# First attention: one value product for a pair of heads of the same group, with the scaling moved to GpSimd

## The diff under test

Pairs are made of neighbouring heads of one group, so both heads meet the same keys and values (the bias, the sinks and the weights' columns are laid out for that on the host, and the logits use `kst[(j + 1) // 4]`). The hi and lo parts of a group's values stand side by side as one 128-column weight `VS`. A key block takes two passes, one with `PT_hi` and one with `PT_lo`, over up to 512 columns: two blocks of queries by two heads. The upper 64 rows of the result are the products with the values' hi part, the lower 64 those with the lo part. ScalarE copies the lower rows out of PSUM (`low`), VectorE adds them to the upper rows, and GpSimd multiplies by `RB`. This goes by four quarters per pair instead of two halves. GpSimd also spreads the inverse sums (`wide`), which ScalarE did.

```diff
-    vz = pair("vz", [8, 192], O_V + 32 * KB, O_V + 38 * KB)
+    VS = at("VS", [2, 8, P], O_V + 32 * KB, F32R)
+    s_low = [at(f"slow{i}", [512], O_V + (40 + 2 * i) * KB) for i in range(2)]
...
+    def evict_step(j, s):
+
+        return (j - 1, 3) if s == 1 else (j, s // 2 - 1) if s % 2 else None
...
     def swa_pool(pool):
+        def wide(j):
+            pool.wait_ge(*sw.dve("inverse", j))
+            if j:
+                pool.wait_ge(*sw.pe("row", j - 1, 1))
+            pool.e.tensor_copy(r_wide[:].rearrange("p n (h d) -> p (n h) d", h=2),
+                               rden.unsqueeze(2).to_broadcast([P, 16, 64])).then_inc(*sw.pool.one("wide", j))
+
+        def scale(j, m):
+            raw, c = out_of(j, m // 2)[0], slice(256 * (m % 2), 256 * (m % 2) + 256)
+            pool.wait_ge(*sw.dve("out", j, m))
+            pool.wait_ge(*sw.act("row", j, m // 2))
+            pool.e.tensor_tensor(raw[:, c], raw[:, c], RB[:, 256 * m:256 * m + 256], ALU.mult).then_inc(
+                *sw.pool.one("out", j, m))
...
         def split(j, i):
             raw, hi, _ = out_of(j, i)
-            act.wait_ge(*sw.dve("out", j, i))
+            act.wait_ge(*sw.pool("out", j, 2 * i + 1))
...
+        def lower(j, m):
+            act.wait_ge(*sw.pe("times_v", j, 2 * m + 1))
+            if j or m > 1:
+                act.wait_ge(*sw.dve("out", *O_BLOCKS[4 * j + m - 2]))
+            act.e.activation(s_low[m % 2][rows_of(0), :], bank(B_O[m % 2])[rows_of(1), :], ACT.Copy).then_inc(
+                *sw.act.one("low", j, m))
...
-                if now and s == rows_at(j)[0] - 1:
-                    act.wait_ge(*sw.dve("inverse", j))
-                    if j:
-                        act.wait_ge(*sw.pe("row", j - 1, 1))
-                    act.e.activation(r_wide[:].rearrange("p n (h d) -> p (n h) d", h=2),
-                                     rden.unsqueeze(2).to_broadcast([P, 16, 64]),
-                                     ACT.Copy).then_inc(*sw.act.one("wide", j))
+                if evict_step(j, s) in O_BLOCKS:
+                    lower(*evict_step(j, s))
...
-        def out(j, i):
-            dve.wait_ge(*sw.pe("times_v", j, 3 + 4 * i))
-            dve.wait_ge(*sw.act("row", j, i))
+        def out(j, m):
+            i, x = m // 2, bank(B_O[m % 2]).rearrange("p (n h q) -> p n h q", n=2, h=2)
+            y = s_low[m % 2][:].rearrange("p (n h q) -> p n h q", n=2, h=2)
+            raw = out_of(j, i)[0][:, 256 * (m % 2):256 * (m % 2) + 256].rearrange("p (n q) -> p n q", n=2)
+            dve.wait_ge(*sw.act("low", j, m))
...
-            dve.e.tensor_tensor(out_of(j, i)[0], bank(B_O[i]), RB[:, half(i)],
-                                ALU.mult).then_inc(*sw.dve.one("out", j, i))
+            for h in range(2):
+                o = dve.e.tensor_tensor(raw[rows_of(h)], x[rows_of(0), :, h, :], y[rows_of(0), :, h, :], ALU.add)
+            o.then_inc(*sw.dve.one("out", j, m))
...
-                    pe.wait_ge(*sw.act("wide", j))
+                    pe.wait_ge(*sw.pool("wide", j))
...
-        if j and kb == 0:
-            pe.wait_ge(*sw.dve("out", j - 1, 0))
-        if j and kb == 3:
-            pe.wait_ge(*sw.dve("out", j - 1, 1))
-        spans = ((0, 256),) if kb not in (3, 7) else ((0, 128), (128, 256)) if kb == 3 else ((0, 128),)
-        for h in range(2):
-            for c0, c1 in spans:
-                q0 = kb * P + c0
-                o = psum[:, B_O[q0 // 512], q0 % 512:q0 % 512 + c1 - c0]
-                m = mm3(pe.e, o, [vz[x][:, kb, 64 * h:64 * h + 128] for x in range(2)],
-                        [PT[u % 3][x][:, 256 * h + c0:256 * h + c1] for x in range(2)],
-                        (kb, c0, h) in ((0, 0, 0), (3, 128, 0)), (kb, c0, h) in ((3, 0, 1), (7, 0, 1)), True)
-        m.then_inc(*sw.pe.one("times_v", j, kb))
+        if (kb == 0 or kb % 2) and kb < 7:
+            before = 4 * j + (kb + 1) // 2 - 2
+            if before >= 0:
+                pe.wait_ge(*sw.dve("out", *O_BLOCKS[before]))
+        v, p, m = VS[:, j // 4, kb, :], PT[u % 3], kb // 2
+        for x in range(2):
+            if kb % 2 == 0:
+                o = pe.e.matmul(bank(B_O[m % 2]), v, p[x][:], start=(kb, x) == (0, 0), stop=False,
+                                skip_group_check=True)
+                continue
+            o = pe.e.matmul(bank(B_O[m % 2], 256, 512), v, p[x][:, 0:256], start=False, stop=x == 1,
+                            skip_group_check=True)
+            if kb < 7:
+                o = pe.e.matmul(bank(B_O[1 - m % 2], 0, 256), v, p[x][:, 256:512], start=x == 0, stop=False,
+                                skip_group_check=True)
+        o.then_inc(*sw.pe.one("times_v", j, kb))
```

More of the change, by code:

```diff
@@ L550, in in_dve @@
         dve.e.memset(f(zeros[:]), 0.0).then_inc(*si.dve.one("zeros"))
-        zeros_beside_v(dve)
         make_lo(dve, T_K)
@@ L630, in _program @@
     spill_in = [Loads(sem(f"os_in{i}")) for i in range(3)]
-    sw = Stage(sem, "swa", pool=False)
+    sw = Stage(sem, "swa")
     def mx(j, n, h):
@@ L654, in rows_at @@
         return (3, 4) if j == 7 else (2, 3)
+    def evict_step(j, s):
+        return (j - 1, 3) if s == 1 else (j, s // 2 - 1) if s % 2 else None
+    O_BLOCKS = [(j, m) for j in range(8) for m in range(4)]
     T_Q = [tile("w_q", j, ("q", j)) for j in range(8)]
@@ L659, in _program @@
                 ("q", 0, 1, 0), ("q", 0, 1, 1))
-    sw.dve.plan(("vz0", 0), ("vz0", 1), ("nsink",), ("kl", 0, 0), ("kl", 1, 1), ("qr", 0, 0), ("kl", 0, 1),
+    sw.dve.plan(("nsink",), ("kl", 0, 0), ("kl", 1, 1), ("qr", 0, 0), ("kl", 0, 1),
                 ("q", 0, 0, 0), ("q", 0, 0, 1), ("qr", 0, 1), ("q", 0, 1, 0), ("q", 0, 1, 1))
@@ L682, in _program @@
                 sw.dve.plan(("vl", 0), ("vl", 1))
-            if now and s == rows_at(j)[0] - 1:
-                sw.act.plan(("wide", j))
+            if evict_step(j, s) in O_BLOCKS:
+                sw.act.plan(("low", *evict_step(j, s)))
             if exps_at(j, s):
@@ L717, in _program @@
                 sw.dve.plan(("sum", j), ("inverse", j))
-            if s == 1 and j > 0:
-                sw.dve.plan(("out", j - 1, 1))
+            if evict_step(j, s) in O_BLOCKS:
+                sw.dve.plan(("out", *evict_step(j, s)))
             if s == 3 and j > 0:
                 sw.dve.plan(("split", j - 1, 1))
-            if s == 5 and now:
-                sw.dve.plan(("out", j, 0))
             if s == 7 and now:
                 sw.dve.plan(("split", j, 0))
+    for j in range(9):
+        if j < 8:
+            sw.pool.plan(("wide", j))
+        if j:
+            sw.pool.plan(("out", j - 1, 3))
+        if j < 8:
+            sw.pool.plan(*[("out", j, m) for m in range(3)])
     for j in range(8):
@@ L753, in v_blocks @@
         src = bank(B_T[i]).rearrange("p (n h d) -> p n h d", n=4, h=2)
-        return src, vz[x][:, 4 * i:4 * i + 4, :].rearrange("p n (a d) -> p n a d", d=64)[:, :, 0:3:2, :]
+        return src, VS[:].rearrange("p h n c -> p n h c")[:, 4 * i:4 * i + 4, :, 64 * x:64 * x + 64]
     def turned(j, kb, ap):
-        return ap.rearrange("p (h q) -> p h q", h=2)[:, :, 0:256 if kb < 7 else 128]
+        return ap[:, 0:512 if kb < 7 else 256]
     def swa_pool(pool):
+        def wide(j):
+            pool.wait_ge(*sw.dve("inverse", j))
+            if j:
+                pool.wait_ge(*sw.pe("row", j - 1, 1))
[7 more added lines that the diff above has]
+                *sw.pool.one("out", j, m))
         for z in range(2):
@@ L763, in swa_pool @@
             pool.e.dma_start(bS[z][:], A["bias"][z]).then_inc(bias_in[z].sem, 16)
-        for j in range(-1, 6):
+        for j in range(-1, 9):
+            if 0 <= j < 8:
+                wide(j)
             if j > 0:
+                scale(j - 1, 3)
+            if j == 6:
+                pool.wait_ge(*sw.pe("q", 7, 1))
+                for i in range(2):
+                    pool.wait_ge(*spill_out[i].at(10))
+                for k in range(5):
+                    reload(pool, k)
+            if j == 7:
+                for i in range(2):
+                    pool.wait_ge(*sw.pe("turn", 6, 7))
+                    pool.e.dma_start(X[:, 2 * i:2 * i + 2, :], A["xT"][:, 2 * i:2 * i + 2, :]).then_inc(xr_in[i].sem, 16)
+                for i in range(2):
+                    pool.wait_ge(*spill_out[i].at(12))
+                reload(pool, 5)
+            if 0 <= j < 8:
+                scale(j, 0)
+            if 0 < j < 7:
                 pool.wait_ge(*sw.dve("split", j - 1, 1))
                 spill(pool, j - 1, 1)
-            if j >= 0:
-                pool.wait_ge(*sw.dve("split", j, 0))
-                spill(pool, j, 0)
+            if 0 <= j < 8:
+                scale(j, 1)
             if j + 3 < 8:
@@ L773, in swa_pool @@
                 pool.e.dma_start(bS[(j + 3) % 2][:], A["bias"][j + 3]).then_inc(bias_in[(j + 3) % 2].sem, 16)
[L774 to L786, removed]
+            if 0 <= j < 8:
+                scale(j, 2)
+            if 0 <= j < 6:
```

(29 more changed lines are left out.)

## What the kernel has to compute

```python
q = q.reshape(B_, nb, BLOCK, KV, G, HD)          # KV = 2 groups, G = 8 heads each
kb, vb = with_prev(k), with_prev(v)              # previous block beside the own one
s = jnp.einsum('bnqkgd,bnskd->bnkgqs', q, kb).astype(jnp.float32) * (HD ** -0.5)
logits = jnp.where(mask[None, :, None, None], s + bias, NEG)
m = jnp.maximum(jnp.max(logits, axis=-1, keepdims=True), sink)
p = jnp.exp(logits - m)
probs = p / (jnp.sum(p, axis=-1, keepdims=True) + jnp.exp(sink - m))
o = jnp.einsum('bnkgqs,bnskd->bnqkgd', probs.astype(vb.dtype), vb)
return o.reshape(B_, T, SWA_HEADS * HD) @ w_o
```

## Where the time went without the edit

| | |
|---|---|
| time, median of 3 | 2140.07 us |
| the profiled execution | 2137.59 us, span 2135.3 us |
| TensorE busy | 2096.7 us (98% of the span) |
| VectorE busy | 1649.7 us (77%) |
| ScalarE busy | 1134.4 us (53%) |
| GpSimd busy | 192.1 us (9%) |
| granted TensorE clock, mean | 0.996 of full speed |
| chain that ended last | TensorE 88%, VectorE 7%, ScalarE 3%, DMA 1% |

### Profiler output for the unedited kernel

One profiled execution on the slowest core, in us unless ns is written; L12 is line 12 of the kernel. 1 busy time (PEld: TensorE's weight loads), 2 busy tenths in 40 slices (PEclk: granted clock), 3 DMA queues, 4 the chain that ended last, 5 costly groups with the idle time before them and its releaser, 6 DMA issues.

```text
span 2135.3 us, 28166 instructions
## 1 busy us (share of the span) xinstructions
PE 2096.7 (98%) x10916; PEld 1765.4 (83%) x10916; DVE 1649.7 (77%) x2603; ACT 1134.4 (53%) x1770; POOL 192.1 (9%) x274
## 2 busy tenths in 40 slices
PE   9999999999999999999999999999999999899997
PEld 7899888888888888888888988888888877688885
DVE  7777658998887997897564264688888866799997
ACT  6777535444444433554432242677777325588885
POOL 0000200000001000000111042000000101111112
PEclk9999999999999999999999999999999999999999
DMA  4122812655559998752453112000001714999997
GB/s 157 50 70 60 296 69 94 210 181 186 183 202 396 395 346 304 230 200 43 148 178 108 46 50 86 10 1 1 1 11 48 293 50 182 345 383 384 384 384 251
DMA packets 114998, 374.55 MB, mean 175 GB/s; under 512 B 13440, under 2 KB 13728, under 8 KB 113200
## 3 DMA queue, kind: packets, MB, share of 16 engines
q1 hardware_dynamic: 86544, 273.00, 34.9%
q0 software_dynamic: 27168, 95.56, 13.5%
q10 hardware_dynamic: 1152, 4.19, 0.5%
HBM read 303.48 MB, written 69.21 MB: 175 GB/s over the span
## 4 chain that ended last, share of the span: by engine, by line
PE 88%; DVE 7%; ACT 3%; DMA 1%; issue 1%; POOLq 0%; SPq 0%; POOL 0%; ACTq 0%
PE psum L99 26%; PE psum L100 26%; PE psum L101 26%; PE psum L3310 3%; PE psum L3323 2%; PE psum L1072 1%; ACT MP_hi L3407 1%; DVE small L3452 1%; DVE MP_lo L3497 1%; PE psum L1041 1%; ACT PB L3379 1%; PE psum L4346 1%; DVE idx L3968 1%; DVE w_lo L286 1%; DVE cur L3971 1%; DVE vals L3966 1%
## 5 line engine op out<-in xcount | busy, mean ns | idle before, releaser
L277 ACT ACTIVATE w_hi<-rawe 128x1024 fp32r<-128x1024 f32 x210 | 216.5, 1056 | 149.1 <-DVE rawe L1797 71.9
L99 PE MATMUL psum<-U_hi,w_hi 128*128 128x512 f32 x688 | 273.0, 397 | 0.5 <-DVE U_lo L560 0.3
L286 DVE TENSOR_TENSOR w_lo<-rawe,w_hi 128x1024 fp32r<-128x1024 f32 x210 | 248.5, 1221 | 31.5 <-ACT w_hi L277 30.8
L100 PE MATMUL psum<-U_lo,w_hi 128*128 128x512 f32 x688 | 268.7, 391 | 0.0
L101 PE MATMUL psum<-U_hi,w_lo 128*128 128x512 f32 x688 | 268.5, 390 | 0.0
L286 DVE TENSOR_TENSOR w_lo<-raw,w_hi 128x1024 fp32r<-128x1024 f32 (+2 forms) x167 | 189.5, 1142 | 81.2 <-ACT w_hi L277 81.1
L277 ACT ACTIVATE w_hi<-raw 128x1024 fp32r<-128x1024 f32 (+3 forms) x168 | 164.3, 984 | 79.0 <-PE psum L101 40.3
L99 PE MATMUL psum<-B_hi,w_hi 128*128 128x512 f32 x448 | 175.5, 392 | 0.9 <-ACT cbuf L1513 0.9
L99 PE MATMUL psum<-w_hi 128*128 128x512 f32 x448 | 175.0, 391 | 0.0
L101 PE MATMUL psum<-B_hi,w_lo 128*128 128x512 f32 x448 | 174.5, 390 | 0.0
L100 PE MATMUL psum<-B_lo,w_hi 128*128 128x512 f32 x448 | 174.5, 389 | 0.0
(11 more groups left out here) (569 smaller groups left out, 5093.0 us busy)
## 6 DMA issues: line engine op xcount, KB each, us to landing
rawe<-in_w_e SPq DMA_DIRECT2D x112, 512.0 KB, 18.0
rawe<-in_w_dn SPq DMA_DIRECT2D x70, 512.0 KB, 6.1
rawx<-in_w_e SPq DMA_DIRECT2D x56, 512.0 KB, 18.6
rawe<-ta SPq DMA_DIRECT2D x43, 512.0 KB, 6.9
ta<-cbuf SPq DMA_DIRECT2D x64, 256.0 KB, 2.5
raw<-in_w_dn SPq DMA_DIRECT2D x26, 512.0 KB, 6.2
ta<-rg SPq DMA_DIRECT2D x48, 256.0 KB, 2.0
raw<-in_w_e SPq DMA_DIRECT2D x24, 512.0 KB, 17.8
```

Of the source, the lines that this page charges most:

```text
L99: e.matmul(o, l[0], r[0], start=first, stop=False, skip_group_check=skip)
L100: e.matmul(o, l[0], r[1], start=False, stop=False, skip_group_check=skip)
L277: act.e.activation(hi, src, ACT.Copy).then_inc(w_hi, 1)
L286: dve.e.tensor_tensor(lo, src, f(hi), ALU.subtract).then_inc(w_lo, 1)
```

## On the chip

Change in run time: +0.88%.

The change makes the kernel slower: 2158.9 us (2155.11 to 2161.39) against 2139.48 us for the kernel before in the same session, a ratio of 1.0088 with a 95% interval of 1.0073 to 1.0103. That is about 19 us.

What follows compares the result with a forecast made beforehand. The prediction took TensorE to bound the attention: 3.0 us saved a pair, about 1.2 us given back to waits, so six pairs at 1.8 us make 11 us. It predicted 2129 us, range 2119 to 2139.

Steps and rivals of the forecast that it cites:

- TensorE saves 3.0 us a pair: Attention's value products: 54 passes (6.5 us a pair) become 8 of 512 and 14 of 256 columns (3.5 us).
- VectorE gets about 21 us of work in a pair, ScalarE 19.7: Attention, per pair: VectorE loses two products, gains eight adds (94% of new period); ScalarE loses the spread, gains four copies.
- About 1.2 us a pair is given back to waits: Attention, per pair: waits from VectorE's uneven load and the spread's little slack on GpSimd take back about 1.2 us.
- GpSimd's spread of the inverse sums: Attention: 1024 columns on GpSimd estimated at 2 to 3.5 us, between VectorE's inverse and TensorE's transposes two steps later.
- The named way to the slower side: Attention: spread over 4 us; its chain stops TensorE over 3 us every pair, ending about 2146 us; slower had chance 0.07.
- All stages behind only start earlier: Stages after the attention: all are TensorE-bound and only start earlier.
- half-height adds: Attention on VectorE: eight adds a pair of half the rows, estimated at 0.35 to 0.4 us each.

## Looking back

### Why the prediction was wrong

The forecast was 11 us faster, 2129 us; the kernel became 19 us slower. The main cause: in each of the first six pairs of heads TensorE stopped twice, 3.63 us in all in the pair below, until VectorE's adds freed a bank of PSUM, the memory TensorE writes its results to. The adds stood in VectorE's queue behind query subtractions whose results TensorE reads only three steps later; one in four of these was stretched by GpSimd. With only those subtractions moved behind the adds, the kernel took 2141.9 us in place of 2158.9.

The account of one pair on TensorE, from the starts of its matmuls, waits taken out and summed by themselves:

| us in a pair | before | after |
|---|---|---|
| value products | 6.85 | 4.18 |
| transposes of the exponentials | 2.62 | 3.11 |
| query projection, logits, spread sums | 15.88 | 16.03 |
| wait for the adds | 0 | 3.63 |
| wait for the query weights' low part | 0 | 0.93 |
| sum | 25.35 | 27.88 |

The transposes are 30 in both columns. The 0.49 us that they gain lie right ahead of the two stops, where the next matmul, after taking out the idle time, starts 0.27 us behind the last transpose in place of 0.03: that time belongs to the stops too.

From pair to pair (by the first transpose of the spread sums) the kernel after falls behind by 2.5 us in the first five, by another 1.5 us in two of these, and by 1.9 us in the sixth, 17.6 us in all.

- **"TensorE saves 3.0 us a pair": right in kind, a little large.** The value products fell from 54 to 22 passes and by 6.85 - 4.18 = 2.67 us. What the forecast left out is the first pass behind each of the eight groups of transposes: the next one started after 0.32 us in place of 0.23 for 512 columns, and after 0.20 in place of 0.12 for 256.
- **"VectorE gets about 21 us of work in a pair, ScalarE 19.7": too low.** They had 22.46 and 20.42. Without arithmetic on GpSimd VectorE had 21.19, so its own share of the estimate was good; the 1.27 us on top came from the other engine.
- **"About 1.2 us a pair is given back to waits": this is the step that failed.** It was 3.63 + 0.93 = 4.56 us, and 5.05 us with the time behind the last transposes. That took the whole saving and 2.5 us more. Two things were missed. The first is how short the hand-over of a PSUM bank became. Before, a half of a pair lay in a bank and had three or four steps between VectorE's product and the next use. With quarters, what the adds of step 1, 3 or 5 free is wanted by TensorE in the step right after (that of step 7 two steps on). In steps 1 and 5 the query subtractions stand ahead of the adds, and there it stopped; in steps 3 and 7, where they don't, TensorE didn't stop for the adds. A sum of busy times (VectorE at 94% of the period) could not show that: the order within a step decided it.
- **The second is what GpSimd does to VectorE.** The forecast put GpSimd's spread of the inverse sums at 2 to 3.5 us and watched whether it would be ready in time for the transposes that read it; it took 1.04 to 1.56 us, and those never waited. The spread slowed VectorE instead. Beside it one of the two query subtractions took 1.42 us in place of 0.69, and the subtraction for the weights' low part took 1.76 us beside a scaling product in place of 1.22. With the spread back on ScalarE and all else left, the kernel took 2151.2 us; with no arithmetic on GpSimd at all (the scaling left out) 2145.0 us. The subtraction for the weights' low part before the change, and beside the scaling after it, with the instruction that runs ahead of it:

```profile
L286 DVE TENSOR_TENSOR w_lo<-raw,w_hi 128x1024 fp32r<-128x1024 f32 x8 | 9.8, 1222 | 0.0
```

```profile
117.60 0.69 DVE L949 TENSOR_TENSOR O_lo<-Oraw,O_hi 128x512 fp32r<-128x512 f32 x1
118.21 1.76 DVE L286 TENSOR_TENSOR w_lo<-raw,w_hi 128x1024 fp32r<-128x1024 f32 x1
```

```profile
117.66 1.23 POOL L782 TENSOR_TENSOR Oraw<-Oraw,RB 128x256 f32<-128x256 f32 x1 [1.09 <-DVE Oraw L943]
```

- **The named way to the slower side had the right engine and the wrong path.** It had a spread of over 4 us on GpSimd hold up TensorE through the transposes and end at 2146 us. Those transposes stood idle for 0.0 us; GpSimd's harm went through VectorE.
- **The clock took a further part.** In a pair of 29.41 us the granted clock was 0.94 of full speed on average: after a stop of 2.21 us eight logit passes took 1.51 us, where the same eight took 1.03 in the next pair at 2.4 GHz, and the projection's 512-column passes came every 0.43 us in place of 0.23 while the granted clock was 0.50, that is 1.2 GHz. That pair was 1.53 us longer than the next, which had a stop of the same length ahead of it and kept its clock. Two pairs ran so, about 3 of the 19 us. With the spread alone back on ScalarE the pairs took 27.15 us each and the clock stayed at full speed in them. Why it fell in one pair and not in the next, these runs don't show.
- **"All stages behind only start earlier" holds with the sign turned.** The MLP's first work on its buffer `cbuf` comes 17.8 us later (355.4 in place of 337.6 us) and its last begins 17.8 us later too (664.5, 646.7); the span ends 19.7 us later. What the attention lost was handed on nearly as it was; the last 1.9 us come behind this stage, and no run isolates them.
- **Where the gain would have been.** With queries last and no arithmetic on GpSimd (the scaling left out, which a whole kernel would still have to pay for) the kernel took 2134.7 us, a pair 24.75 us: 2.67 us fewer in the value products, but 1.18 us of waits, and 0.7 us behind the last transposes in three places of a pair where the next weight load waited. With the weights' low part moved ahead as well the waits only changed place (1.03 us) and the time stayed, 2133.7 us. VectorE then ran without a pause for 7.5 us where two pairs meet: what moves ahead there delays something else.

### What to carry to other kernels

When a change cuts a result into smaller pieces that share the same two buffers, count the steps between the last write, the eviction and the next use of each buffer, and look at what stands ahead of the eviction in its engine's queue: an engine that is 80% busy can still stop the bottleneck in every round. Put what frees a buffer ahead of what is needed later. Before moving work to GpSimd, look for VectorE instructions with two operands in SBUF beside it, and charge their stretch to VectorE.

### What the runs showed of the hardware

Which VectorE instructions GpSimd slows went by their operands here, and by which of the two started first. The durations of one query subtraction over the whole run (two inputs in SBUF, the on-chip memory that VectorE and GpSimd both read) and of GpSimd's spread, each as least, median and greatest ns, in the kernel after:

```profile
L929 DVE TENSOR_TENSOR q<-qr,q x32: 678/687/1416, 42.7 to 238.7; 64x512 fp32r<-64x512 f32 x32
```

```profile
L775 POOL COPY r_wide<-small x8: 1037/1552/1556, 66.4 to 257.0; 128x1024 f32<-128x1024 f32 x8
```

Both lose: the copy takes 1.04 us in the two pairs where no query subtraction runs beside it and 1.55 in the six others, and in each of these six it is the second of the two subtractions that takes 1.41 to 1.42 us; the first, which starts just ahead of the copy, keeps its 0.69. With the scaling it is the same: the subtraction `O_lo` (two inputs in SBUF) that starts 0.06 us ahead of a scaling product takes its 0.69 us, the product then takes 1.23 us in place of 0.74, and the subtraction behind it, for the weights' low part, 1.76 in place of 1.22.

The instructions of VectorE that read one operand from PSUM kept their time: `PT_lo` of 512 columns took 688 ns on average after the change and 689 before it, and the 13 of 56 that ran beside GpSimd's arithmetic 686. One of them, and the scaling product that runs beside it:

```profile
126.52 0.69 DVE L984 TENSOR_TENSOR PT_lo<-psum,PT_hi 128x512 fp32r<-128x512 f32 x1
```

```profile
126.57 0.74 POOL L782 TENSOR_TENSOR Oraw<-Oraw,RB 128x256 f32<-128x256 f32 x1 [2.11 <-DVE Oraw L943]
```

This is what the Trainium skill states on the page "SBUF — State Buffer", section "Who interferes with whom": a VectorE instruction with two SBUF inputs contends with a GpSimd instruction that reads SBUF, one with at most one SBUF input outside the two-port modes doesn't. The trace agrees, with up to 1.42 us against 0.69 for the first kind and 686 ns beside GpSimd against 689 before the change for the second.

The half-height adds (64 partitions by 256 columns, eight a pair), which the forecast put at 350 to 400 ns, took 414 ns each. The subtraction for `PT_lo` of 128 partitions by 256 columns, the same operation with one operand in PSUM too, took 424 ns. Halving the partitions saved next to nothing.
